# A decoder layer on one core: the whole input projection made in the front stage in three passes of split parts, with queries, keys and gates sent to later stages through DRAM

## What was changed

The front stage now makes all 4000 columns. It splits the turned rows and every block of w_in into a high float32r part (ScalarE) and the rest (VectorE), and makes each product in three passes: 28 blocks of 128 columns by two halves of the rows, then the differential values for all eight row tiles. Queries and keys are split as they leave PSUM and stored to DRAM, the gates pass through the sigmoid and are stored too. The MLA stage loses its value products, the differential stage all its projections: it loads split queries and keys head by head, one head ahead. The merge stage loses the products and splits of the gates and loads the finished gates. The arithmetic of the attention steps themselves stays as it was.

```diff
+LATENTS, GATES_AT = 4, 4 + 2 * DIFF_HEADS
+BLOCKS, DV_PIECES = GATES_AT + 2 * KT, KT // 2
+RAW_PLACES, PART_PLACES = 3, 4
+UNITS = [(b, h) for h in range(2) for b in range(LATENTS)] + [(b, h) for b in range(LATENTS, BLOCKS) for h in range(2)]
...
 def stage_front(g, io):
...
         @block.gpsimd
+            def store_split(i):
+                pool.wait_ge(split_lo, 2 * i + 2)
+                for y in range(2):
+                    pool.dma_start(g.heads[i // 2, i % 2, y], split_out[:, i % 2, y, :].bitcast(F32)).then_inc(heads_out[i % 2], 16)
...
+            for i in range(2 * KT):
+                pool.wait_ge(gated, 2 * i + 2)
+                pool.dma_start(g.gate_rows[i], gate_out[:, i % 2, :]).then_inc(gates_out[i % 2], 16)
...
         @block.scalar
+            def tile_high(t):
+                act.wait_ge(turned, t + 1)
+                nc.scalar.activation(h_hi[:, :, t * P:(t + 1) * P], bank(g, 4 + 2 * (t % 2), 2).rearrange("p (k t) -> p k t", k=KT), ACT.Copy).then_inc(h_hi_ready, 1)
+
+            def w_high(p):
+                act.wait_ge(w_raw_in[p % RAW_PLACES], raw_landed(p))
+                if p >= PART_PLACES:
+                    act.wait_ge(made, last_unit(p - PART_PLACES) + 1)
+                nc.scalar.activation(part[p % PART_PLACES][:, 0], raw[p % RAW_PLACES], ACT.Copy).then_inc(w_hi_ready, 1)
+
+            def latent_square(n):
+                act.wait_ge(made, n + 1)
+                i = latent_no(n)
+                act.wait_ge(lat_out, i + 1)
+                if i >= 4:
+                    act.wait_ge(lat_sum, i - 3)
+                nc.scalar.activation(sq[i % 4], unit_bank(n), ACT.Square).then_inc(lat_sq, 1)
...
         @block.tensor
+            def unit(n, ks=range(KT)):
+                b, h = UNITS[n]
+                if ks.start == 0:
+                    pe.wait_ge(w_lo_ready, b + 1)
+                    pe.wait_ge(h_lo_ready, 4 * h + 4)
+                    bank_free(n)
+                w, out = block_part[b % PART_PLACES], unit_bank(n)
                 for k in ks:
-                    last = nc.tensor.matmul(bank(g, 4 + 2 * (m % 2) + h), wst[:, m, k, :], ht[:, k, h * HALF:(h + 1) * HALF],
-                                            start=(k == 0), stop=(k == KT - 1))
-                return last
+                    x_high, x_low = h_hi[:, k, half_of(h)], h_lo[:, k, half_of(h)]
+                    nc.tensor.matmul(out, w[:, 0, k, :], x_high, start=(k == 0), stop=False)
+                    nc.tensor.matmul(out, w[:, 0, k, :], x_low, start=False, stop=False)
+                    last = nc.tensor.matmul(out, w[:, 1, k, :], x_high, start=False, stop=(k == KT - 1))
+                if ks.stop == KT:
+                    last.then_inc(made, 1)
...
             pe.wait_ge(shaped, 4)
-            for t in range(5):
+            for t in range(4):
                 turn(t)
...
+            for t in range(4, TT):
+                unit(t // 2 - 2, range(0, 4) if t % 2 == 0 else range(4, KT))
                 turn(t)
+            unit(2)
+            unit(3)
+            pe.wait_ge(h_lo_ready, TT)
             pe.wait_ge(rows_in, 10 * 16)
...
+            for i in range(3):
+                add_squares(i)
+            unit(4)
+            unit(5)
+            add_squares(3)
+            unit(6)
+            add_squares(4)
+            unit(7)
             pe.wait_ge(row_out, 1)
...
+            add_squares(5)
+            for n in range(HEAD_UNITS, len(UNITS)):
+                unit(n)
+                if n == 12:
+                    flip_rows()
+                if 14 <= n < 14 + TT:
+                    value(n - 14)
+            for q in range(DV_PIECES):
...
+                        x_high, x_low = h_hi[:, k, t * P:(t + 1) * P], h_lo[:, k, t * P:(t + 1) * P]
+                        nc.tensor.matmul(bank(g, t), x_high, w[:, 0, a, :], start=(k == 0), stop=False)
+                        nc.tensor.matmul(bank(g, t), x_high, w[:, 1, a, :], start=False, stop=False)
+                        last = nc.tensor.matmul(bank(g, t), x_low, w[:, 0, a, :], start=False, stop=(k == KT - 1))
...
         @block.vector
                 if t + 1 < TT:
                     normalise(t + 1)
...
+                tile_low(t)
+                if t in (3, 5, 7):
+                    w_low((t - 3) // 2)
+            w_low(3)
             dve.wait_ge(rows_in, 10 * 16)
...
+            latent_out(0)
+            positions()
+            latent_out(1)
+            argument(0.0, arg_sin)
+            latent_out(2)
...
 def stage_mla(g, io):
...
-                    if kind == VALUES:
-                        last = nc.tensor.matmul(unit_bank(n), ht[:, k, p * P:(p + 1) * P], wdv[:, k, :], start=(k == 0), stop=(k == KT - 1))
...
 def load_head(g, io, sp, h):
...
+    first, second = slice(0, DIFF_DIM), slice(DIFF_DIM, P)
+    tiles = g.head[h % 2].bitcast(F32)
+    for c, comp in enumerate((first, second)):
+        for n, kind, high, low in ((c, QUERY, 0, 1), (2 + c, KEY, 0, 0), (4 + c, KEY, 1, 1)):
+            sp.dma_start(tiles[first, n, :], g.heads[h, kind, high, comp, :]).then_inc(g.head_in[h % 2], 16)
+            sp.dma_start(tiles[second, n, :], g.heads[h, kind, low, comp, :]).then_inc(g.head_in[h % 2], 16)
...
 def stage_diff(g, io):
...
-                for n in range(ahead):
-                    for k in range(KT):
-                        project(n, k)
                 score(0, 0)
                 score(0, 1)
                 for u in range(DIFF_STEPS):
                     if u + 1 < DIFF_STEPS:
                         score(u + 1, 0)
-                    for n, k in fill[u][0]:
-                        project(n, k)
-                    if u + 1 < DIFF_STEPS:
                         score(u + 1, 1)
-                    for n, k in fill[u][1]:
-                        project(n, k)
...
 def stage_merge(g, io, scope):
...
-                    if j < 2:
-                        sums, hi, lo, k0 = bank(g, 4 * h + 2 + j), y_hi, y_lo, 4 * j
...
-                    else:
-                        sums, hi, lo, k0 = bank(g, 4 * h + j // 2 - 1), h_hi, h_lo, 4 * (j % 2)
...
-                nc.scalar.activation(gate[:, 2 * h + b, :], bank(g, 4 * h + b), ACT.Sigmoid).then_inc(gated, 1)
...
+            def load_gates(f):
+                for j in range(2):
+                    sp.dma_start(gate[:, f % 2, j, :], g.gate_rows[2 * f + j]).then_inc(gate_in[f % 2].sem, 16)
```

More of the change, by code:

```diff
@@ L164, in segments, with rounded @@
         g.arena[n] = scope.enter_context(g.nc.sbuf_tensor(f"arena{n}_{g.generation}", [P, sizes[n]], F32))
+        g.place[n] = g.nc.sbuf_base - 4 * sizes[n]
     g.generation += 1
+def rounded(g, name, off, n):
+    for start, end, place in zip(SEGMENTS, SEGMENTS[1:] + (ARENA,), g.place):
+        if start <= off and off + n <= end:
+            return g.nc.alloc_sbuf_tensor_at(name, [P, n], mybir.dt.float32r, offset=place + 4 * (off - start))
+    raise ValueError("a region lies across segments of the arena")
 def parts(g, scope, n, rows=8):
@@ L230, in bank, with last_unit, first_column, raw_landed @@
     return g.banks[:, b * HALF:(b + n) * HALF]
-DV_EARLY = 3
+LATENTS, GATES_AT = 4, 4 + 2 * DIFF_HEADS
+BLOCKS, DV_PIECES = GATES_AT + 2 * KT, KT // 2
+RAW_PLACES, PART_PLACES = 3, 4
+UNITS = [(b, h) for h in range(2) for b in range(LATENTS)] + [(b, h) for b in range(LATENTS, BLOCKS) for h in range(2)]
+HEAD_UNITS, GATE_UNITS = 2 * LATENTS, 2 * GATES_AT
+KEY, QUERY = 0, 1
+def last_unit(b):
+    return LATENTS + b if b < LATENTS else 2 * b + 1
+def first_column(b):
+    if b < 2:
+        return b * P
+    if b == 2:
+        return OFF_KV
+    if b < GATES_AT:
+        h, kind = divmod(b - LATENTS, 2)
+        return (OFF_DK, OFF_DQ)[kind] + P * h
+    f, j = divmod(b - GATES_AT, 2)
+    return OFF_GATE + j * D + f * P
+def raw_landed(p):
+    return 16 * (p // RAW_PLACES + 1) + (32 if p % RAW_PLACES == 0 and p >= 3 else 0)
 def stage_front(g, io):
@@ L297, in _ @@
                 sp.dma_start(shifted[:, h, :], src).then_inc(row_moved, 16)
+            sp.wait_ge(lat_sum, 6)
+            load_pair(g, io, sp, 0)
+            for p in range(8, BLOCKS + DV_PIECES):
+                load_piece(p)
             sp.wait_ge(row_moved, 16 + 16 * DIFF_HEADS)
@@ new lines, in gate @@
+            def gate(n):
+                b, h = UNITS[n]
+                i = b - GATES_AT
+                act.wait_ge(made, n + 1)
+                if i >= 2:
+                    act.wait_ge(gates_out[i % 2], 16 * (i // 2))
+                nc.scalar.activation(gate_out[:, i % 2, half_of(h)], unit_bank(n), ACT.Sigmoid).then_inc(gated, 1)
+            act.dma_start(gain_row, io.norm_mix.partition_broadcast(P)).then_inc(gains_in, 16)
+            act.wait_ge(filled, 6)
+            for t in range(TT):
+                tile_square(t)
+                if t >= 1:
+                    tile_high(t - 1)
+                if t in (3, 5, 7):
+                    w_high((t - 3) // 2)
@@ L343, in _ @@
+            tile_high(TT - 1)
```

(195 more changed lines are left out.)

497 lines of the change are left out of this document (197 added, 300 removed).

## The computation

```python
def hybrid_layer(x, pos, ...):
    h = rmsnorm(x, norm_mix)                       # 1024 rows of 1024
    proj = h @ w_in                                # 1024 x 4000 columns
    q_a, kv_a, dq, dk, dv, gates = jnp.split(proj, IN_SPLITS, axis=-1)
    # widths: 256, 128 + 32, 512, 512, 512, 2048
    q = (rmsnorm(q_a, mla_q_norm) @ w_q_b)         # 8 heads of 64 + 32
    kv = (rmsnorm(kv_a[..., :128], mla_kv_norm) @ w_kv_b)
    y_mla = mla_attention(...)                     # causal, rotary key from kv_a[..., 128:]
    # 4 heads with two score maps each, bias by distance, causal
    s = einsum(q_d, k_d) * 64 ** -0.5 + bias
    a = softmax(s[0]) - lam * softmax(s[1])
    y_diff = rmsnorm(a @ v_d, diff_subln) * 0.8
    g = sigmoid(gates)
    merged = g[:, :1024] * (y_mla @ w_up_mla) + g[:, 1024:] * (y_diff @ w_up_diff)
    x = x + merged @ w_out
    x = x + moe_ffn(rmsnorm(x, norm_ffn), ...)     # top 4 of 32 experts
    return x                                       # then a final rmsnorm
```

## Baseline

| | before |
|---|---|
| median time of three runs | 2711.68 us (2707.43 to 2712.75) |
| span of the profiled execution (its own time from first to last instruction) | 2708.7 us |
| PE busy | 2573.9 us (95%) |
| PEld busy | 2166.2 us (80%) |
| DVE busy | 1577.7 us (58%) |
| ACT busy | 1144.7 us (42%) |
| differential stage, first matmul to last store | 382.7 to 621.4 us |

### Profiler output for the unedited kernel

One profiled execution on the slowest core, in us unless ns is written; L12 is line 12 of the kernel. 1 busy time (PEld: TensorE's weight loads), 2 busy tenths in 40 slices (PEclk: granted clock), 3 DMA queues, 4 the chain that ended last, 5 costly groups with the idle time before them and its releaser, 6 DMA issues.

```text
span 2708.7 us, 44690 instructions
## 1 busy us (share of the span) xinstructions
PE 2573.9 (95%) x15134; PEld 2166.2 (80%) x15135; DVE 1577.7 (58%) x2805; ACT 1144.7 (42%) x1865; POOL 318.1 (12%) x327
## 2 busy tenths in 40 slices
PE   7999989988999997999999999999999999999995
PEld 3366655557888785888888999999999999999994
DVE  5645446775222456777777888875455445445444
ACT  2234324544111335555555666663333333333333
POOL 1000000000000125111111111111112112211211
PEclk9999999999999997999999999999999999999997
DMA  5000010002111474966666888889999999999994
GB/s 148 5 6 5 16 33 16 1 1 71 50 48 43 161 150 125 317 216 216 214 214 214 253 260 256 262 257 305 348 343 338 341 345 335 343 347 335 343 346 162
DMA packets 424968, 527.45 MB, mean 195 GB/s; under 512 B 28117, under 2 KB 334809, under 8 KB 424857
## 3 DMA queue, kind: packets, MB, share of 16 engines
q1 hardware_dynamic: 403816, 464.31, 53.0%
q0 software_dynamic: 20032, 62.11, 9.6%
q10 hardware_dynamic: 1040, 0.00, 0.0%
HBM read 482.23 MB, written 44.14 MB: 194 GB/s over the span
## 4 chain that ended last, share of the span: by engine, by line
PE 58%; DMA 1%; issue 0%; DVE 0%; ACT 0%; SPq 0%; POOLq 0%; POOL 0%; DVEq 0%; ACTq 0%
PE banks L2164 21%; PE banks L2225 17%; PE banks L2176 12%; PE banks L2177 7%; PE banks L2148 1%; DMA acc_rows<-arena,rows 1%; DMA arena<-acc_rows 0%; DMA arena<-h_rows,rows 0%; DVE parts L2432 0%; DVE parts L2415 0%; SPq L2083 0%; DVE arena L2576 0%; POOLq L2109 0%; ACT arena L2404 0%; ACT parts L2306 0%
## 5 line engine op out<-in xcount | busy, mean ns | idle before, releaser
L2164 PEld LDWEIGHTS banks<-arena,arena 128*128 128x128 f32 x5376 | 603.5, 192 | 1.6
L2164 PE MATMUL banks<-arena,arena 128*128 128x128 f32 x5376 | 603.6, 275 | 0.0
L2176 PE MATMUL banks<-parts 128*128 128x512 f32 (+1 forms) x1536 | 497.8, 369 | 8.1 <-issue 8.1
L2225 PE MATMUL banks<-parts 128*128 128x512 f32 x2064 | 479.5, 391 | 0.0
L2225 PEld LDWEIGHTS banks<-parts 128*128 128x128 f32 x2064 | 384.3, 188 | 78.6
L2177 PE MATMUL banks<-parts 128*128 128x256 f32 x1536 | 430.8, 280 | 0.0
L2428 DVE TENSOR_TENSOR parts<-arena,parts 128x1024 fp32r<-128x1024 f32 x264 | 314.5, 1222 | 57.5 <-ACT parts L2299 57.3
L2176 PEld LDWEIGHTS banks<-parts 128*128 128x128 f32 x1536 | 289.1, 188 | 44.1 <-issue 8.3
L2177 PEld LDWEIGHTS banks<-parts 128*128 128x128 f32 x1536 | 290.4, 189 | 0.4
L2461 DVE TENSOR_SCALAR arena<-banks,arena 128x128 f32<-128x128 f32 x336 | 101.9, 345 | 317.5 <-PE banks L2164 313.8
L2432 DVE TENSOR_TENSOR parts<-arena,parts 128x1024 fp32r<-128x1024 f32 x192 | 233.6, 1222 | 80.8 <-ACT parts L2306 78.7
(11 more groups left out here) (337 smaller groups left out, 3458.7 us busy)
## 6 DMA issues: line engine op xcount, KB each, us to landing
arena<-in_w SPq DMA_DIRECT2D x264, 1024.0 KB, 7.8
arena<-in_w SPq DMA_DIRECT2D x66, 2048.0 KB, 12.7
arena<-in_x SPq DMA_DIRECT2D x16, 512.0 KB, 8.8
merge_raw<-in_w_in SPq DMA_DIRECT2D x32, 256.0 KB, 2.9
arena<-in_w_in SPq DMA_DIRECT2D x11, 512.0 KB, 5.8
h_rows<-arena POOLq DMA_DIRECT2D x10, 512.0 KB, 7.8
acc_rows<-arena SPq DMA_DIRECT2D x8, 512.0 KB, 5.4
arena<-acc_rows SPq DMA_DIRECT2D x8, 512.0 KB, 6.4
```

Of the source, the lines that this page charges most:

```text
L2164: last = nc.tensor.matmul(bank(g, 2 * (c % 2) + s)[:, a * JOB:a * JOB + P], w1[c][:, s, k, a * P:(a + 1) * P], xt[:, k, 0:P], start=(k == ...
L2176: nc.tensor.matmul(sums[:, :, 0:rows], first_part[p][:, 0, k, :], x_both[:, :, k, 0:rows], start=(k == 0), stop=(k == KT - 1))
L2225: last = nc.tensor.matmul(bank(g, 2 * c + h), x[:, f, h * P:(h + 1) * P], second_part(q, wide)[:, y, a, :], start=(f == 0 and x is act_hi ...
```

## A guess before measuring

TensorE was taken to bound the front and the merge and nearly both attention stages. Terms of +289, -27, -73 and -175 us summed to +14, taken as +11: 2723 us, between 2701 and 2743.

## Timing with the edit

The edit cost 5.0% of the run time.

| | before | after |
|---|---|---|
| median time | 2709.55 us (4 runs, 2707.09 to 2712.75) | 2846.53 us (4 runs, 2844.01 to 2849.04) |
| ratio | 1 | 1.0505, 95% interval 1.0493 to 1.0518 |
| span of the profiled execution | 2708.7 us | 2844.7 us |
| PE busy | 2573.9 us (95%) | 2600.2 us (91%) |
| DVE busy | 1577.7 us (58%) | 1570.1 us (55%) |

The kernel is 137 us slower; the forecast summed to 14 us and took 11. The windows of the kernel after (window, length, busy us of PE, PEld, DVE, ACT and POOL, granted clock, DMA share, GB/s) answer to the earlier trace rows: the first is the front stage, the second an attention stage, the third the merge.

What follows compares the result with a forecast made beforehand.

Steps and rivals of the forecast that it cites:

- the sum: Whole kernel: +289 - 27 - 73 - 175 = +14 us, taken as +11, with no term behind the merge.
- +289 for the front: Front stage: 512 products of 0.68 us, opening, other work and 12 us of waits; ends near 407 us, not 118.
- -27: MLA stage: its 40 plain products are 34 us on TensorE, busy 37 of 40 us; 27 us come back.
- -73: Differential stage: 18 us of opening disappear, and four heads take 166 us where 221 follow it; 73 us fewer.
- -175: Merge stage: 256 split products and the splits leave it, 175 us fewer.
- slower weights: Expert stage, the experiments' theory B: weights arrive more slowly; 2845 to 2855 us with the loop moved back; no chance given.
- The last head of the kernel before: Differential stage: almost without projections, it took 41.7 us for eight stores; four such heads make 166 us.
- 0.68 us for three: Split products: three passes cost about 0.68 us, from 177 loads in 40 us; used for the front's 512 products.
- The waits for the low parts of the weights: Front stage: part of an estimated 12 us of waits, with those for VectorE's chain of latents and rotary angles.
- its way to the other side: Front without 12 us of waits, differential heads of 37 instead of 41 us: ends at 2686 us; faster had chance 0.18.

## Review

### Why the prediction was wrong

**The main cause of the 137 us is an instruction fetch in VectorE's loop over the experts, in a stage that the change doesn't touch.** It accounts for an estimated 110 us of them; the stages that the change does touch account for 24. The change altered the number of VectorE instructions ahead of that loop, and with it the place in the program of the loop's some 300 instructions. In its new place the loop is fetched again in every job: the instruction queue brings packets of 8192 bytes five times in each of the 33 jobs, and VectorE stands still meanwhile. Between the branch at the loop's end and the first instruction inside the next job it took under 3 us before; after, it takes some 6 us in full jobs, 9 in middle ones (128 to 192 rows) and 17 in narrow ones (at most 128). With 92 instructions added ahead of the loop, which only wait for what is always fulfilled, the changed kernel took 2740.9 us instead of 2846.5, and its instruction packets fell from 196 to 35. With 36 such instructions added at the same point to the kernel before, and nothing of the change, that kernel took 2824.3 us instead of 2710.4, with 195 packets instead of 34; with 128 of them it took 2721.5 us (one run) with 34 packets. The time from the first job to the last was 1536.9 to 1537.0 us in the kernel before and the two others without the fetches, and 1646.8 and 1651.4 in the two with them.

**The step that failed is the one that wasn't taken**: the sum, +289 for the front, -27, -73 and -175 for the two attention stages and the merge, ended with the merge, and everything behind it was put at zero without a reason. Between the first work of the output stage and the end, 1807.1 us became 1918.7, +111.6 us. Nothing in the rows of before stated this danger openly, but two things pointed to it: a rolled loop of some 300 instructions on an engine that TensorE depends on in each job, and an instruction queue with so few packets (34) that the loop must run without fetches. The diff, for its part, takes instructions away from VectorE and adds others, ahead of that loop. That VectorE had a lead of some 15 us a narrow job and no more could be read as well: it waited 313.8 us for TensorE in 21 of them. The fetches add about 14 us to each, which takes up this lead, and TensorE waits for VectorE instead.

**That the full jobs lost almost nothing fits.** But for the first, which went from 68.8 to 74.8 us, they take 68.8 us before and after. Middle jobs went from 57.6 to about 66 us, and narrow ones from 40.4 to between 41.5 and 44.5, but for the first of them (39.5 to 48.8). A full job gets only some 3.5 us of standstill, the branch of the narrow jobs being one that it doesn't take; that it covers these by TensorE's longer work is an explanation from the traces, and no run took it apart.

**A rival, slower weights, was wrong, though the page of the profile suggests it.** In the slices of the narrow jobs the DMA moved 312 to 321 GB/s instead of 335 to 348, and the median time from issue to landing of the 1024 KB weight pieces rose from 7.8 to 10.9 us. That follows from the holes and is not their cause: with the loop in its old place the changed kernel shows 335 to 351 GB/s there and 7.9 us, and the kernel before with 36 instructions added, whose tensors are all as they were, shows 11.2 us.

**Up to the output stage the arithmetic held, with one term mis-sized.** MLA was forecast at 27 us less and gave 26.7; the differential stage at 73 less and gave 74.6; the merge at 175 less and gave 176.6. The differential stage is the instructive one: its projections were 109 us of TensorE, and a third of that came back. Not all of it as waits: TensorE's idle time in the stage rose from 32.5 to 47.0 us, and the rest came back in its busy time, while its granted clock in the stage was 0.85 instead of 0.94. The last head of the kernel before, which had almost no projections, had shown the pace: 41.7 us for eight stores, four times 41.7 are 167 us, and from the first score to the last store 164 were measured. The front was forecast to cost 289 us more and cost 302. An estimated 10 of the 13 us are the rate of the split passes: 0.68 us for three was read from the merge, where 177 weight loads fit in 40 us, but in the front only 172 do, at a granted clock of 1.00 in both; 1536 passes times the difference (40/172 - 40/177 us) are 10 us. Why the passes are slower there was not found. With every buffer shifted back by 32 bytes a partition the rate was 172 too, and DMA traffic doesn't go with it: the merge of the kernel after has its 177 beside 99 GB/s, and the front 173 in a window with 27 GB/s. Beyond that the clock of the window from 40 to 60 us was 0.76 while TensorE was busy 14.25 of 20 us. The waits for the low parts of the weights came to 11.7 us, the one before the first product included, where 12 were forecast for the waits. The front is where the +24.4 us instead of +14 come from, and the changed kernel with its loop in place ends, without its padding, at an estimated 2733 us, 0.8% slower.

**So the direction of the forecast rested on sound terms, but the time lay far outside its range**, 2701 to 2743 us. The changed kernel with the loop moved back lies inside it. Two small steps of the forecast had no working: it took +11 us where its own sum gave +14, and its way to the other side, 12 us of waits gone and four heads of 37 instead of 41 us, gives 14 - 12 - 16 = -14 us or about 2698 us, not the 2686 that it named. Neither bears on the miss.

The Trainium skill states the mechanism, in the page Runtime: NRT & Kernel Launch, section Instruction fetch mechanics: an engine's instruction memory is refilled in blocks, prefetch is sequential, and a taken branch to a target outside of what is held forces a fetch before execution goes on. The traces here agree, with the "issue" hole of 9.6 us at the loop's edge, about 5 us without a record behind the taken branch of each narrow job, and five packets a job. They differ from the page in size: it gives 16 KiB for a block, and the packets on the queue that changes here have 8192 bytes (1.61 MB in 196 packets), while those of q8 have 16384. Whether two of the smaller ones fill one block isn't shown.

### What to carry to other kernels

Where a kernel ends in a rolled loop that runs without instruction fetches, every edit ahead of it can cost or give per cents without touching its work: compare the packets of the instruction queues on the two pages before explaining a change of time, and pad or shorten the code ahead of the loop until they are few again. Check first whether the time moved in a stage that was edited, by subtracting stage boundaries; here that gave 24 us inside and 112 outside. For work moved out of an overlapped stage, a stretch of the same trace that already runs without it gives its length better than the engine's busy time does.

### What the runs showed of the hardware that was not expected

- The place of a loop of 302 or 303 VectorE instructions decides whether it is fetched: the whole program has 34 or 35 packets when it begins at 18 or 19 modulo 128 of the built program, and about 160 more when it begins at 54 or 55. Three programs show it for each place. Where exactly the limit lies, and whether it repeats every 128 or every 256 instructions, wasn't tried.
- The price is not that of the bytes (1.3 MB in all) but of the standstill: 106 and 114 us for the program by the two pairs of kernels, over 3 us a job on average, though VectorE stands still for an estimated 3.5 us more than before in a full job, 6 in a middle one and 14 in a narrow one; the rest is hidden by the waits that it had anyway.
- The same three passes of 128x512 run at 172 weight loads in 40 us in one stage and 177 in another, at a granted clock of 1.00; the cause stays open.
- An instruction on VectorE that only waits for a semaphore that is long fulfilled costs about 0.09 us (128 of them, 11 us, from one run; 0.10 us apart in its trace).
